# Gathered value rows for two of five token tiles in a product-key expert mixer, and gate matmuls that write their bank with a step of four

**Trace summary.** How to read it: one execution, slowest core, us unless ns; L and a number is a source line. 1 busy time by engine, 2 the same in 40 slices (tenths; PEclk the granted TensorE clock), 3 DMA queues, 4 the chain that set the end, 5 groups by cost and what they waited for, 6 DMA issues and landing times.

```text
span 2644.7 us, 40496 instructions
## 1 busy us (share of the span) xinstructions
PE 2495.8 (94%) x15847; PEld 1491.8 (56%) x15847; DVE 1564.7 (59%) x2760; ACT 1048.2 (40%) x1342; POOL 396.3 (15%) x209
## 2 busy tenths in 40 slices
PE   6998679998899999999999899999999999999999
PEld 3445445455466777767767544444445655665564
DVE  5432567464469948888894466666674444444443
ACT  5555335343343456657656422222222232222220
POOL 2442022222221332223222100000000000000000
PEclk9999579999999999999999999999999999999999
DMA  4342064325120337447458654544544232223210
GB/s 169 115 163 80 18 237 166 134 91 192 48 81 9 130 132 227 154 158 240 154 167 251 231 208 174 187 187 170 189 168 159 92 117 109 99 91 135 91 40 40
DMA packets 180580, 370.59 MB, mean 140 GB/s; under 512 B 10801, under 2 KB 92738, under 8 KB 172290
## 3 DMA queue, kind: packets, MB, share of 16 engines
q1 hardware_dynamic: 88946, 278.02, 29.4%
q10 hardware_dynamic: 82240, 41.94, 5.3%
q0 software_dynamic: 9296, 49.29, 5.1%
HBM read 292.28 MB, written 76.68 MB: 140 GB/s over the span
## 4 chain that ended last, share of the span: by engine, by line
PE 78%; DVE 11%; issue 4%; ACT 3%; DMA 3%; POOL 1%; SPq 0%; DVEq 0%; ACTq 0%; POOLq 0%
PE banks L744 31%; PE banks L728 24%; PE banks L352 12%; PE banks L757 2%; PE banks L702 2%; DVE arena L1731 1%; POOL arena L928 1%; DVE arena L1748 1%; DVE arena L1754 1%; DVE arena L1752 1%; ACT arena L1080 1%; DMA arena<-mv_c 1%; DVE arena L1716 1%; DVE arena L1713 1%; DVE arena L1715 1%
## 5 line engine op out<-in xcount | busy, mean ns | idle before, releaser
L728 PE MATMUL banks<-arena 128*128 128x320 f16 x6144 | 855.5, 301 | 9.8 <-POOL arena L1020 5.1
L744 PE MATMUL banks<-arena 128*128 128x512 f16 x3840 | 833.4, 380 | 4.2 <-DVE arena L1822 4.2
L728 PEld LDWEIGHTS banks<-arena 128*128 128x128 f16 x6144 | 604.0, 99 | 249.3 <-issue 10.6
L744 PEld LDWEIGHTS banks<-arena 128*128 128x128 f16 x3840 | 376.2, 98 | 457.2 <-DVE arena L1822 5.0
L1822 DVE TENSOR_TENSOR arena<-arena,banks 128x512 f32<-128x512 f32 x320 | 217.4, 685 | 258.6 <-PE banks L744 258.1
L352 PE MATMUL banks<-arena 128*128 128x512 f16 x1632 | 359.1, 382 | 5.7 <-POOL arena L928 4.1
L352 PEld LDWEIGHTS banks<-arena 128*128 128x128 f16 x1632 | 160.2, 98 | 199.1 <-issue 7.4
L1269 ACT ACTIVATE arena<-arena 128x1024 f16<-128x1024 f32 x128 | 133.7, 1044 | 349.7 <-PE banks L744 349.7
L1020 POOL TENSOR_TENSOR arena<-arena 128x1024 f16<-128x1024 f32 x84 | 187.6, 2234 | 512.8 <-ACT arena L1294 459.6
L1272 ACT ACTIVATE arena<-banks 128x640 f32<-128x640 f32 x128 | 90.0, 703 | 412.6 <-PE banks L728 411.4
L928 POOL TENSOR_TENSOR arena<-arena 128x2048 f16<-128x2048 f32 x40 | 162.8, 4075 | 354.0 <-ACT arena L1036 353.8
(11 more groups left out here) (215 smaller groups left out, 2031.4 us busy)
## 6 DMA issues: line engine op xcount, KB each, us to landing
arena<-u_t SPq DMA_DIRECT2D x128, 512.0 KB, 3.9
arena<-v_t SPq DMA_DIRECT2D x128, 512.0 KB, 4.5
w_dram<-arena ACTq DMA_DIRECT2D x20, 2048.0 KB, 9.7
arena<-w_dram SPq DMA_DIRECT2D x32, 1280.0 KB, 5.5
g_dram<-arena SPq DMA_DIRECT2D x80, 320.0 KB, 2.3
arena<-g_dram SPq DMA_DIRECT2D x80, 320.0 KB, 6.3
arena<-w_in SPq DMA_DIRECT2D x12, 1024.0 KB, 5.0
arena<-bias_p POOLq DMA_DIRECT2D x32, 256.0 KB, 3.1
```

The source lines that it names most:

```text
L728: mm = pe.matmul(PS[:, 2 * (k % 2) + i, 0:320], u16[:, k % 4, a, kk, :], b[:, kk, 320 * i:320 * i + 320], start=(kk == 0 and x == 0), stop ...
L744: mm = pe.matmul(PS[:, bank, :], a16[:, s, a, t * P:(t + 1) * P], v16[:, s, b, half * 512:(half + 1) * 512], start=(e == 0 and x == 0), st ...
```

**Old kernel.**

| | us |
|---|---|
| median of 3 runs | 2646.16 (2646.08 to 2647.04) |
| the profiled execution | 2646.49 |
| its span, first to last instruction | 2644.7 |
| first z matmul | 852.5 |
| first choice of experts handed to PE (line 1759) | 957.5 |
| the last one | 1363.1 |
| first y matmul | 1492.2 |
| last y add begins | 2640.93 |

**Task.**

```python
def peer_ffn(h, w_pq, sub_keys1, sub_keys2, expert_u, expert_v):
    ...
    v1, i1 = lax.top_k(s1, P_TOPK)
    v2, i2 = lax.top_k(s2, P_TOPK)
    cand = (v1[..., :, None] + v2[..., None, :]).reshape(n, P_HEADS, P_TOPK * P_TOPK)
    cand_idx = (i1[..., :, None] * P_NKEYS + i2[..., None, :]).reshape(n, P_HEADS, P_TOPK * P_TOPK)
    top_s, top_pos = lax.top_k(cand, P_TOPK)
    idx = jnp.take_along_axis(cand_idx, top_pos, axis=-1).reshape(n, P_HEADS * P_TOPK)
    gate = jax.nn.softmax(top_s, axis=-1).reshape(n, P_HEADS * P_TOPK).astype(xt.dtype)
    ...
        act = jax.nn.gelu(jnp.einsum('td,tkd->tk', xblk, expert_u[iblk]), approximate=False) * gblk
        return jnp.einsum('tk,tkd->td', act, expert_v[iblk])
```

**Modification.**

`SPARSE = 2`: the last two of the five token tiles, 256 tokens (`TS`), get their v side by gathering; the other three, 384 tokens (`TD`), stay dense.

- All 128 z tiles run ahead, but only for the 256 gathered tokens: 24 matmuls of 256 columns a tile (`early_tile`, banks 0 to 3 in turn). `LEAD` is 40 tiles, a round has 24 tiles (`ROUND`), there are three rounds (`ND = 3`), and 16 tiles follow. The gelus go to memory with the elements of one expert and 256 tokens in a row (`g_tile`).
- The u rows are loaded a second time (`load_u_again`), and z for the 384 dense tokens is made between the y blocks, 24 matmuls of 384 columns a tile, from the first block on. Gelus are no longer loaded back in bulk.
- `y_block` has 6 groups instead of 10.
- DVE chooses experts for all five tiles, but writes one-hots for three. For the last two it computes row numbers and element numbers (`row_i`, `elem_i`) and keeps the gates. ACT waits for both (`pick_s`) before it begins on the dense part.
- POOL, once it has made the last low half for the start of the dense part, gathers: for each of the 128 choices of a token and each of the two tiles one indirect DMA of 128 single gelus of 4 bytes (`fetch_elements`), and one of 128 rows of v, 4 KB each (`fetch_rows`, eight slots).
- DVE multiplies gathered gelus by gates (`coefficients`) and adds each gathered row times its coefficient to X (`add_row`, a scalar_tensor_tensor of 1024 numbers), eight in each block, between the y adds.
- In `gate_batch` a matmul writes its 128 columns to the bank with a step of four, so the four tokens of a bank lie side by side, and ACT's copy reads the bank in order and writes runs of four.

```diff
+            def expert_tile(k, n, cols, first=False):
                 pe.wait_ge(u_sp, n + 1)
                 if not first:
-                    pe.wait_ge(z_ge, n - 1)
...
+                    pe.wait_ge(z_ge, n - 3)
+                for kk in range(KT):
+                    for x, (a, b) in enumerate(((0, hhi), (0, hlo), (1, hhi))):
+                        mm = pe.matmul(PS[:, k % 4, 0:cols.stop - cols.start], u16[:, k % 4, a, kk, :], b[:, kk, cols],
+                                       start=(kk == 0 and x == 0), stop=(kk == KT - 1 and x == 2))
...
-                            mm = pe.matmul(PS[:, 4 + q, j * P:(j + 1) * P], oh[:, 3 * slot + x, g, :, i],
+                            mm = pe.matmul(PS[:, 4 + q, :].rearrange("p (e t) -> p t e", t=4)[:, j, :],
+                                           oh[:, 3 * slot + x, g, :, i],
...
-                            act.activation(stage[:, (j // 2) % 2, :, c:c + 4].rearrange("p e t -> p t e"),
-                                           PS[:, 4 + q, :].rearrange("p (t e) -> p t e", t=4), ACT.Copy,
+                            act.activation(stage[:, (j // 2) % 2, :, c:c + 4],
+                                           PS[:, 4 + q, :].rearrange("p (e t) -> p e t", t=4), ACT.Copy,
...
+            def fetch_elements(b):
+                if b >= 2:
+                    pool.wait_ge(coef_s, b - 1)
+                for s in range(EB * b, EB * (b + 1)):
+                    for x in range(SPARSE):
+                        pool.indirect_dma_start(out=coef[:, x, s:s + 1], out_offset=None, in_=g_elem,
+                                                in_offset=bass.IndirectOffsetOnAxis(ap=elem_i[:, x, s:s + 1], axis=0))\
+                            .then_inc(e_in[b % 2], 16)
+
+            def fetch_rows(b):
+                for s in range(EB * b, EB * (b + 1)):
+                    for x in range(SPARSE):
+                        q = SPARSE * s + x
+                        if q >= VSLOTS:
+                            pool.wait_ge(row_s, CREDIT + q - VSLOTS + 1)
+                        pool.indirect_dma_start(out=vrow[:, q % VSLOTS, :], out_offset=None, in_=v_rows,
+                                                in_offset=bass.IndirectOffsetOnAxis(ap=row_i[:, x, s:s + 1], axis=0))\
+                            .then_inc(r_in[q % VSLOTS], 16)
...
+            def coefficients(par, B):
+                dve.wait_ge(e_in[par], B * (8 * EB * SPARSE) + (16 - 8 * par) * EB * SPARSE)
+                c = coef[:, :, bass.ds(B * EB, EB)]
+                dve.tensor_tensor(c, c, gate[:, :, bass.ds(B * EB, EB)], ALU.mult).then_inc(coef_s, 1)
+                dve.wait_ge(coef_s, B + 1)
+
+            def add_row(B, j):
+                x = j % SPARSE
+                dve.wait_ge(r_in[j], B * 16 + 16)
+                dve.wait_ge(row_s, B * (EB * SPARSE) + (CREDIT + j - 1))
+                dve.scalar_tensor_tensor(out=X[:, ND + x, :], in0=vrow[:, j, :],
+                                         scalar=coef[:, x, bass.ds(B * EB + j // SPARSE, 1)], in1=X[:, ND + x, :],
+                                         op0=ALU.mult, op1=ALU.add).then_inc(row_s, 1)
+
+            def block_pass(par, B, last=False):
+                for g in range(2 * ND):
+                    if not last and g < EB:
+                        u_low(g, B * EB + (NK + 2 * EB + g))
                     y_add(par, B, g)
...
+                    if g == 0:
+                        coefficients(par, B)
+                    add_row(B, g)
+                for k in range(EB):
+                    if not last:
+                        gated_tile(k, par, B + 2)
+                    if k < EB * SPARSE - 2 * ND:
+                        add_row(B, 2 * ND + k)
```

More of the change, by code:

```diff
@@ L36 @@
 TG = 32
-NTG = T // TG
+SPARSE = 2
+ND = NT - SPARSE
+TD = ND * P
+TS = SPARSE * P
+NTG = TD // TG
 USCALE = 1024.0
@@ L248, in peer_stream_step @@
         oh_s = sem("onehots_ready")
-        gst = [sem(f"gelu_stored{i}") for i in range(2)]
-        g_in = [sem(f"gelu_loaded{i}") for i in range(2)]
+        gst = [sem(f"gelu_stored{i}") for i in range(4)]
+        pick_s = sem("rows_chosen")
+        e_in = [sem(f"chosen_gelu_loaded{i}") for i in range(2)]
+        r_in = [sem(f"chosen_row_loaded{i}") for i in range(VSLOTS)]
+        coef_s = sem("coefficients_ready")
+        row_s = sem("row_added")
         wg_mm = sem("gate_mm_done")
@@ L863, in _ @@
+            with sp.Fori(0, NBLK - 2) as i:
+                for k in range(EB):
+                    load_u(k, i * EB + (2 * EB + k))
+                    store_gelu(k + 2, i * EB + (k + 2))
+            for k in range(EB):
+                load_u_again(k, k)
+                store_gelu(k + 2, NK - EB - 2 + k)
+            for k in range(2):
+                store_gelu(k + 2, NK - 2 + k)
+            for k in range(EB):
+                load_u_again(k, EB + k)
             for s in range(2):
                 sp.wait_ge(wst_s[s], CREDIT + 16 * (NTG // 2))
-                sp.wait_ge(gst[s], 16 * ((NA - TAIL) // 2))
@@ L1831, in zy_pass @@
-            def zy_pass(par, B):
-                for g in range(2 * NT):
-                    if g % 2 == 0 and g < 2 * EB:
-                        u_low(g // 2, B * EB + (2 * EB + g // 2))
-                    y_add(par, B, g)
-                zy_tiles(par, B + 2)
-            for k in range(EB):
-                y_tile(0, 0, k)
-            y_pass(0, 0)
-            with dve.Fori(0, AHEAD // 2 - 1) as i:
-                for s in range(2):
-                    y_pass(1 - s, i * 2 + (1 + s))
@@ L1849, in _ @@
+            dve.sem_inc(y_ev, CREDIT)
+            dve.sem_inc(row_s, CREDIT)
+            for par in range(2):
+                for k in range(EB):
+                    gated_tile(k, par, par)
+            with dve.Fori(0, NBLK // 2 - 1) as i:
+                for s in range(2):
+                    block_pass(s, i * 2 + s)
             for B in (NBLK - 2, NBLK - 1):
-                for g in range(2 * NT):
-                    y_add(B % 2, B, g)
+                block_pass(B % 2, B, True)
 def kernel(**inputs):
```

320 lines of the change are left out of this document (151 added, 169 removed).

**Forecast.** PE's work was the floor at 2232 us, with DVE the bound in choosing and dense blocks. Start 1380, 30 blocks of 33.5, last two y blocks 31, end 4.5 and 1.8 around the span gave 2422 us; range 2330 to 2670.

**Outcome.** The edit saved 9.5% of the run time.

| | before | after |
|---|---|---|
| median, us | 2646.6 (2646.1 to 2648.5) | 2395.69 (2393.2 to 2399.2) |
| span of the profiled execution | 2644.7 | 2391.0 |
| first choice of experts ready | 957.5 | 991.7 |
| last choice of experts ready | 1363.1 | 1374.7 |
| first y matmul | 1492.2 | 1399.8 |

The ratio is 0.9052, with a 95% interval of 0.9036 to 0.9067: 9.5% faster, where 8.5% was forecast. The forecast of 2422 us was 26 us too slow.

The account below looks back on a forecast made before the run.

Parts of the forecast that it names:

- PE's floor: Whole kernel: PE's work alone comes to 2232 us, 31.1 us a dense block, first transposes at 997.
- A block at 33.5 us: Dense part: DVE's 28.4 us plus 0.3 us for each of 16 gathers, with some waits, sets 33.5 us a block.
- POOL's gather at 1.4 us: Dense blocks: each indirect DMA takes 1.4 us of POOL's own time, 22 us a block, hidden.
- Rival 1: Dense blocks: descriptors bound, an indirect DMA costs POOL over 1.94 us; at 2.4 us each, 2569 us; chance 0.15.
- Rival 2: Dense blocks: DVE stands still while POOL works on a gather; at 1.3 us each, 2887 us, slower; chance 0.17.
- Rival 3: Dense blocks: DMA bound, 9.2 MB at 254 GB/s need 36.3 us a block, 2506 us; chance 0.08.
- The choosing: Rounds before the dense part: DVE, slowed by meetings with POOL, takes 107 us a round; choices end at 1318 and 1358.
- The strided write: Gate matmuls writing with a step of four: taken as no slower, 0 us, at the other end 60 us.
- rival 4: Gate batches: strided bank writes slow the gate matmuls on PE, 2482 us; chance 0.05.
- a row over 3 us: Sign in PE's gate batches: over 3 us each would show that strided bank writes slow the gate matmuls.
- The start at 1380: Start of the dense part: first y block at 1380 us, off by 30 us either way.
- The end: Behind the last two y blocks: 4.5 us to the end of the kernel.

Follow-up runs that it names:

- run 4: The changed kernel with each element gather issued twice, 24 indirect DMAs a block instead of 16: 2601.57 us, ratio 0.9827.
- run 5: The changed kernel without the step of four, POOL's low half of u taken over 4 of 8 inner steps: 2345.12 us, one run.

**Why the prediction held, and where it was off.**

**PE's floor** held: its work came to 31.14 us a block where 31.1 was worked out, and the first transposes to 996.9 where 997 was.

**A block at 33.5 us** was the term that was mis-sized: 31.14. The forecast put 0.3 us of DVE on each gather, between 0 and 1.93. It measured some 0.03 where the two start together and nothing that shows elsewhere (DVE's add at most 1314 ns, and run 4). DVE's row adds followed one another 1.20 us apart, not 1.14; that lay within what DVE had to spare. This is -71 us of the sum.

**POOL's gather at 1.4 us** held: means of 1.31 and 1.49 us, and 0.30 between, so 27 us a block instead of 22. Rival 1 (2.4 us each) did not come, but it was near: run 4 crosses into it with half as many gathers again.

**Rival 2**, DVE locked out at 2887 us, was refuted with the right resource and the wrong price. There is a meeting of a gather and a DVE instruction with two SBUF inputs, and nearly always it is the gather that stands. The Trainium skill's rule (SBUF — State Buffer, Who interferes with whom) is that the second to issue is blocked; for POOL's low half that shows, as in the earlier trace rows, where both stretch. For gathers it shows too, on POOL's side by up to 2.2 us (0.94 to 3.1) and on DVE's by some 0.03: by these lengths a gather needs what they share for a moment only, a subtract for nearly all of its 2.1 us.

**Rival 3**, DMA, had its bound from the best stretch before, 254 GB/s. The blocks ran at 297 GB/s. The highest use seen is no limit.

**The choosing** took 113 us a round to the end of the third choice, not 107: 1336.3 instead of 1318, and 1374.7 instead of 1358. The meetings were rightly named as its pace (run 5). Reckoned likewise, the two runs without the step of four took 110 and 111 us a round, so of the 18 us the choosing itself, sized too small, is 8 to 11, and the step 7 to 10: DVE's 8.6 us of waits for PE, which the forecast did not have, lie in it.

**The strided write** was taken as 0 with an upper bound of 60 us and stood as rival 4 with 0.05. It costs 1.57 us a batch on PE, and 6 to 10 us in all. The prediction asked for a row over 3 us; it is there, at 3.45.

**The start at 1380** was 1399.8: 17 us from the choosing (1374.7 instead of 1358) and 3 behind it, 25.1 us instead of 22. There PE's four z tiles took 17.8 us instead of 15.6, at a granted clock of 0.87 behind its wait of 36.9 us. **The first row** was not in the sum at all. I had costed POOL's gathers by the block, where they hide, and not at their start, where 16 of them stand ahead of the first row and POOL begins 20 us late: 11.65 us on PE, and some at a lower clock. **The end** was 12.6 us and not 4.5: the last three row adds and five stores of 512 KB behind a wait for the last row.

So two errors, -71 and +41, partly cancelled. The number was closer than its steps, and that part is luck.

**What to carry to other kernels.**

A gather on an idle engine cost that engine 1.3 to 1.5 us on the mean and 0.3 to the next, and the compute engine beside it next to nothing; count them against a block's time, and count the first ones apart, since nothing hides those. Before a copy is made faster at the price of the write that feeds it, ask which of the two engines anyone waits for. And where an engine waits at one place, look up its queue for the wait ahead of that: steps moved only past the second win nothing.
